# Recurrence stage of an encoder layer: the input projections spread over odd and even turns, the output additions moved ahead on VectorE

## The chip, the cores and the metric

One Trainium2 chip, all 8 cores. Each core computes one sequence of the batch (2048 tokens, width 1024) and nothing passes between the cores. The metric is the device time of the slowest core in microseconds (us). The times of before are the median of 3 runs; the profile is of one further execution, read on its slowest core, core 1. TensorE (PE) shows two clocks in these traces, 1.2 and 2.4 GHz; "granted clock" is the share of the higher one, so 0.50 is 1.2 GHz.

## The reference, cut to what matters

One layer: a mixer (a gated linear recurrence of 4 heads beside differential attention), then cross-attention, then a mixture of experts. The change touches the recurrence alone:

```
u = h @ w_in                       # columns: q, i (v), g, f forward, f backward, ...
q = silu(u_q);  v = u_i            # 4 heads of 128 columns each
f = lb + (1 - lb) * sigmoid(u_f);  k = 1 - f;  log_f = log(f)      # for each direction
# chunks of 64 tokens, for each head and direction:
bcum = cumsum(log_f);  q_in = q*exp(bcum);  k_in = k*exp(-bcum)
o = mask(q_in k_in^T) v  +  q_in S;     S = exp(b_last) * S + k_out^T v
o = rms_norm(o_forward + o_backward) * silu(u_g)
```

## The kernel before, in words

The kernel runs in eight stages behind one another: embedding norm and small projections, differential attention, the recurrence (`hg_*`, lines 636 to 1029), the output projection, cross-attention, its output projection, the router, the experts with the last norm. Between stages every engine waits until PE, ScalarE (ACT) and VectorE (DVE) have drained (`stage_end`), so a stage that ends earlier moves all that follows.

The recurrence has NB = 32 blocks, numbered k: 4 heads, in each 4 blocks of 512 tokens forward (k mod 8 = 0 to 3) and the same 4 backward (k mod 8 = 4 to 7). `hb(k)` gives head, direction, place and token block. A block goes through the engines in a pipeline of turns that is written out by hand: each engine runs a loop over k from -4 to 32, and in turn k it works on several blocks at once, in a fixed order.

- PE (`hg_pe`, L825): `out_hg_pe(k-1)` (L808, 8 small matmuls, outputs of block k-1 into bank 7), `turn_k_pe(k+1)` (4 transposes of k_in), `scores_hg_pe(k+1)` (8 small matmuls), then the first projection of the turn, then `pairs_pe(k+1)` (L798, 4 small matmuls, the increments of the state), then the other projections of the turn.
- ACT (`hg_act`, L906): three exponentials of block k+2 (`exp_act`), the logarithm of block k+3 (`log_f_act`), the copy of the transposed k of block k+1 (`turn_k_act`, L895, which `pairs_pe` waits for), in forward blocks the copy of the outputs of k-1 (`out_hg_act`), and last the projections of the turn (`piece_act`: tanh for f, silu for q and g).
- DVE (`hg_dve`, L1001): `states_dve(k)` (4 steps of the state), `in_dve(k+2)` (q_in, k_in), `mask_dve(k+1)`, `scan_dve(k+3)` (a scan and two small operations), and last, in backward blocks, `out_hg_dve(k-1)` (L993), which adds the outputs of k-1 to those of the forward direction. `out_hg_pe(k)` writes the same bank 7, so it waits for that addition (semaphore s_oa).
- POOL (`hg_pool`, L734): `k_first_pool`, `states_pool(k)` (the states, decayed and rounded, for `out_hg_pe(k)`), and the loads of projection weights, slice by slice into three buffers, each after the last projection that used its buffer. SP loads three constants ahead of the loop.

A projection ("piece", `piece_pe`, L749) is 8 matmuls of 128x512 over a block of 512 tokens, all on line L373, into one of three PSUM banks in rotation; a piece waits until ACT has taken the piece three before it. `turn_pieces(k)` (L664) lists the pieces of a turn. In even turns k it has f of blocks k+4 and k+5, and in every second pair of even turns two q pieces as well: turns 4, 6, 12, 14, ... have four pieces, turns 0, 2, 8, 10, ... two, odd turns none. ACT takes all pieces of a turn at the end of the same turn. The v projections (`v_pe`, 16 times 8 matmuls on L763) run in turn -1, and the g projections in turns 30 to 32.

Of the kernel before, what the change touches and what calls it, by code (L numbers as in the profile page):

```python
# [24 lines left out]
def build():  # L25
# [40 lines left out]
    with st:  # L66
# [53 lines left out]
        def Rb(off, n):  # L120
            return SR[:, off:off + n]
# [4 lines left out]
        def ps4(b):  # L126
            return ps[b].rearrange("p (a c) -> p a c", c=128)
# [498 lines left out]

        NB = 32

        def hb(k):
            u, i = divmod(k, 4)
            hh, di = divmod(u, 2)
            return hh, di, i, (3 - i if di else i)
# [24 lines left out]
        def nsr(k):  # L659

            return 4 * k - (k + 3) // 4


        def turn_pieces(k):  # L664
            out = []
            if k % 2 == 0 and 0 <= k + 4 < NB:
                for n in (k + 4, k + 5):
                    out.append(("f", hb(n)[0], hb(n)[1], hb(n)[3]))
                if (k + 4) % 8 == 0 or (k + 2) % 8 == 0:
                    h, b = ((k + 4) // 8, 0) if (k + 4) % 8 == 0 else ((k + 2) // 8, 2)  # L670
                    out += [("q", h, 0, b), ("q", h, 0, b + 1)]
            if k >= NB - 2:
                n = 5 * (k - NB + 2)
                out += [("g", i // 4, 0, i % 4) for i in range(n, 16 if k == NB else n + 5)]
            return out

        PIECES = [(k, p) for k in range(-4, NB + 1) for p in turn_pieces(k)]
        PFIRST = {}
        for n, (k, p) in enumerate(PIECES):
            PFIRST.setdefault(k, n)  # L680
        SLICES = []
        for _, p in PIECES:
            if p[0:3] not in SLICES:
                SLICES.append(p[0:3])
        SLAST = [max(n for n, (_, p) in enumerate(PIECES) if p[0:3] == s) for s in SLICES]
        PIDX = {p: n for n, (_, p) in enumerate(PIECES)}
        PBANK = (0, 1, 4)

# [23 lines left out]
        def slice_pool(pool, n):  # L712
            c, hh, di = SLICES[n]
            if n >= 3:
                pool.wait_ge(s_pp, SLAST[n - 3] + 1)
            pool.dma_start(out=Rb(7168 + (n % 3) * 1024, 1024), in_=w_hg_d["qvgf".index(c) * 4 + hh + 4 * di]).then_inc(s_hgw[n % 3], 16)
# [17 lines left out]
        def hg_pool(pool):  # L734
            for n in range(3):
                slice_pool(pool, n)
                if n == 1:
                    pool.dma_start(out=Rb(2048, 4096), in_=w_v_d).then_inc(s_hgv, 16)
            for k in range(-4, NB + 1):
                if 0 <= k + 1 < NB and hb(k + 1)[1]:  # L740
# [3 lines left out]
                for n in range(3, len(SLICES)):  # L744
                    if PIECES[SLAST[n - 3]][0] == k:
                        slice_pool(pool, n)
# [10 lines left out]
        def v_pe(pe):  # L757
            pe.wait_ge(s_hgv, 16)
            for tc in range(16):
                if tc >= 4:  # L760
                    pe.wait_ge((s_va, s_vv)[tc % 2], (tc - 4) // 2 + 1)
                for j in range(8):
                    ins = pe.matmul(ps[(2, 3, 5, 6)[tc % 4]], hT[:, j, tc * 128:(tc + 1) * 128], wv4[:, j, :], start=j == 0, stop=j == 7)  # L763
                ins.then_inc(s_vp, 1)
            pe.wait_ge(s_va, 8)
            pe.wait_ge(s_vv, 8)
# [41 lines left out]
        def out_hg_pe(pe, k):  # L808
            hh, di, i, tb = hb(k)
            p = k % 2  # L810
            pe.wait_ge(s_mk, k + 1)
            if k and hb(k - 1)[1]:
                pe.wait_ge(s_oa, adds_before(k))
            elif k:
                pe.wait_ge(s_oc, k - adds_before(k))
            pe.wait_ge(s_sr, nsr(k + 1))
            for m in range(4):
                a = 3 - m if di else m
                inter = m > 0 or i > 0
                ins = pe.matmul(ps4(7)[:, a, :], vh[hh][:, 4 * tb + a, :], att[p][:, a, :], start=True, stop=not inter)  # L820
                if inter:
                    ins = pe.matmul(ps4(7)[:, a, :], Sr[p][:, m, :], q_in[k % 3][:, a * 128:(a + 1) * 128], start=False, stop=True)
            ins.then_inc(s_ou, 1)

        def hg_pe(pe):  # L825
            pe.wait_ge(s_col, 2)
            for k in range(-4, NB + 1):
                if k == -1:
                    v_pe(pe)
                if k >= 1:  # L830
                    out_hg_pe(pe, k - 1)
                if 0 <= k + 1 < NB:
                    turn_k_pe(pe, k + 1)
                    scores_hg_pe(pe, k + 1)
                mine = range(PFIRST.get(k, 0), PFIRST.get(k, 0) + len(turn_pieces(k)))
                for n in mine[:1]:
                    piece_pe(pe, n)
                if 0 <= k + 1 < NB:
                    pairs_pe(pe, k + 1)
                for n in mine[1:]:  # L840
                    piece_pe(pe, n)
            for n in range(16):

                pe.wait_ge(s_sq, n + 1)
                if n >= 4:
                    pe.wait_ge(s_nv, 2 * (n - 4) + 1)
                pe.matmul(ps[(2, 3, 5, 6)[n % 4]], onesR, nsq[n % 4], start=True, stop=True).then_inc(s_ss, 1)
# [24 lines left out]
        def log_f_act(act, k):  # L872
            hh, di, i, tb = hb(k)
            c = di * 4 + hh
            act.wait_ge(s_pa, PIDX[("f", hh, di, tb)] + 1)
            if k >= 2:
# [26 lines left out]
        def tbs(t, tb):  # L903
            return t[:, tb * 512:(tb + 1) * 512]
# [50 lines left out]
        def in_dve(dve, k):  # L955
            hh, di, i, tb = hb(k)
            c = di * 4 + hh
            dve.wait_ge(s_ex, 3 * k + 1)
            dve.wait_ge(s_pa, PIDX[("q", hh, 0, tb)] + 1)
            if k == 0:  # L960
# [9 lines left out]
        def states_dve(dve, k):  # L970
            hh, di, i, tb = hb(k)
            p = k % 2
            dve.wait_ge(s_dd, k + 1)
            dve.wait_ge(s_ex, 3 * k + 2)
            if k:
                dve.wait_ge(s_sr, nsr(k))
            for m in range(4):
                pair = ps4(5 + p)[:, m, :]
                if i == 0 and m == 0:
                    dve.tensor_copy(Zf[p][:, 0, :], pair).then_inc(s_st, 1)  # L980
                    continue
                z = Zf[p][:, m - 1, :] if m else Zf[1 - p][:, 3, :]
                dve.wait_ge(s_st, 4 * k + m)
                dve.scalar_tensor_tensor(Zf[p][:, m, :], z, dec[k % 3][:, m:m + 1], pair, ALU.mult, ALU.add).then_inc(s_st, 1)
# [8 lines left out]
        def out_hg_dve(dve, k):  # L993
            hh, di, i, tb = hb(k)
            if di:
                dst = tbs(catT[:, hh, :], tb)
                dve.wait_ge(s_ou, k + 1)
                dve.wait_ge(s_oc, 4 * (hh + 1))
                dve.tensor_tensor(dst, dst.bitcast(F32), ps[7], ALU.add).then_inc(s_oa, 1)

        def hg_dve(dve):  # L1001
            dve.tensor_scalar(cols[:, 32:40], cols[:, 40:48], -1.0, None, ALU.mult).then_inc(s_col, 1)
            dve.tensor_scalar(k_first[:, :, 0:64], ident[:, None, 0:64].broadcast_to([128, 4, 64]), 0.0, None, ALU.mult).then_inc(s_col, 1)
            dve.memset(ends[1], 0.0).then_inc(s_col, 1)
            dve.wait_ge(s_hgc, 48)
            dve.wait_ge(s_col, 3)
            for k in range(-4, NB + 1):
                if k == -2:
                    for tc in range(1, 16, 2):
                        dve.wait_ge(s_vp, tc + 1)  # L1010
                        dve.tensor_copy(vh012[:, :, tc * 128:(tc + 1) * 128], ps4((2, 3, 5, 6)[tc % 4])[:, 0:3, :])
                        dve.tensor_copy(vh[3][:, tc, :], ps4((2, 3, 5, 6)[tc % 4])[:, 3, :]).then_inc(s_vv, 1)
                if 0 <= k < NB:
                    states_dve(dve, k)
                if 0 <= k + 2 < NB:
                    in_dve(dve, k + 2)
                if 0 <= k + 1 < NB:
                    mask_dve(dve, k + 1)
                if 0 <= k + 3 < NB:
                    scan_dve(dve, k + 3)  # L1020
                if k >= 1:
                    out_hg_dve(dve, k - 1)
            for n in range(16):
                dst = tbs(catT[:, n // 4, :], n % 4)
                dve.wait_ge(s_na, 2 * n + 2)
                dve.tensor_tensor(dst, dst.bitcast(F32), ps[(2, 3, 5, 6)[n % 4]], ALU.mult).then_inc(s_nv, 1)
                dve.wait_ge(s_nv, 2 * n + 1)
                dve.wait_ge(s_pa, PIDX[("g", n // 4, 0, n % 4)] + 1)
                dve.scalar_tensor_tensor(dst, G_t[n], cols[:, 16 + n // 4:17 + n // 4], dst.bitcast(F32), ALU.mult, ALU.mult).then_inc(s_nv, 1)
# [986 lines left out]
```

## Time and profile before

| | us |
|---|---|
| median of 3 runs | 2803.7 (2797.68 to 2895.27) |
| the profiled execution | 2783.5 |
| its span, core 1 | 2781.9 |
| spans of its 8 cores | 2764.4 to 2781.9 |
| recurrence, first projection to first matmul of the norm | 597.8 to 960.8 |

The profiled execution is 20.2 us under the median. A span runs from the first to the last instruction of a core. In the rows, "idle before" or a number in brackets is the time that the engine had been idle when the instruction began, with the one that released it. A row of a timeline begins with its start and its duration in us. Ends of matmuls are modelled, so the time from one start to the next says more than a duration. L numbers are lines of the kernel before.

### The profile page before, as it was taken

The numbers are of one execution on the slowest core, as the hardware profiler recorded it, in microseconds if no ns is written. First come the engines' busy times: TensorE is split into PE (matmuls) and PEld (weight loads), VectorE is DVE, ScalarE is ACT, GpSimd is POOL, SyncE is SP. The second block draws the span as 40 slices with busy tenths as digits, with TensorE's granted clock in tenths as the row PEclk, the third lists the DMA queues.
The fourth block names the chain that finished last, engine by engine and source line by source line (L and its number), as shares of the span: only waits on it lengthen the run. The fifth ranks groups of instructions, "written<-read, shape, count | busy, mean of one in ns | idle before, by whom it ended". The sixth has DMA issues, their size and how long they took to land.

```text
span 2781.9 us, 39621 instructions; the slowest of 8 cores (2764.4 to 2781.9 us)
## 1 busy us (share of the span) xinstructions
PE 2310.5 (83%) x12119; PEld 1846.7 (66%) x12119; DVE 1390.1 (50%) x2556; ACT 904.7 (33%) x1563; POOL 468.3 (17%) x764
## 2 busy tenths in 40 slices
PE   5789998878778879999348898988898999888883
PEld 4644444447767668778337787777787788777761
DVE  5446677635655354246431444444443444444458
ACT  5357777644554445433001111111111111111113
POOL 0000000002332200000002222222222222222214
PEclk9989999878777779999559999999999999999995
DMA  6110000020000223211619999999999999999963
GB/s 210 36 23 12 12 16 4 1 74 8 24 23 16 76 69 99 78 61 69 235 68 308 336 337 335 336 336 336 338 337 334 339 337 338 339 339 335 337 225 121
DMA packets 101586, 504.85 MB, mean 181 GB/s; under 512 B 13173, under 2 KB 14090, under 8 KB 66698
## 3 DMA queue, kind: packets, MB, share of 16 engines
q0 software_dynamic: 87840, 459.68, 51.7%
q1 hardware_dynamic: 13546, 42.64, 4.6%
q8 instruction: 109, 1.79, 0.3%
q14 instruction: 91, 0.75, 0.1%
HBM read 483.40 MB, written 16.78 MB: 180 GB/s over the span
## 4 chain that ended last, share of the span: by engine, by line
PE 56%; DMA 19%; DVE 12%; issue 6%; ACT 4%; POOL 1%; DVEq 1%; SPq 1%; PEld 0%; ACTq 0%; PEldq 0%; POOLq 0%
DMA SR<-w_gate_up 12%; PE psum L1591 10%; PE psum L373 8%; PE psum L1618 5%; PE psum L466 5%; DMA RB<-w_gate_up 5%; PE psum L1073 4%; PE psum L453 3%; PE psum L439 3%; DVE acc L1714 3%; PE psum L1604 3%; PE psum L1567 2%; PE psum L1578 1%; PE psum L222 1%; ACT SR L545 1%
## 5 line engine op out<-in xcount | busy, mean ns | idle before, releaser
L1591 PE MATMUL psum<-RB,SR 128*128 128x256 f32 x3280 | 453.0, 293 | 53.4 <-DMA SR<-w_gate_up 52.4
L1591 PEld LDWEIGHTS psum<-RB,SR 128*128 128x128 f32 x3280 | 428.1, 199 | 86.4 <-issue 80.3
L1700 DVE TENSOR_TENSOR RB<-sgt,psum 128x256 fp32r<-128x256 f32 x256 | 107.8, 421 | 648.9 <-ACT sgt L1653 620.2
L1653 ACT ACTIVATE sgt<-psum 128x256 f32<-128x256 f32 x256 | 98.8, 386 | 890.5 <-PE psum L1591 890.5
L1714 DVE TENSOR_TENSOR acc<-acc,psum 128x512 f32<-128x512 f32 x480 | 307.2, 681 | 1.3 <-PE psum L1618 1.1
L545 ACT ACTIVATE SR<-psum 128x1024 fp32r<-128x1024 f32 x256 | 259.6, 1027 | 115.1 <-PE psum L453 99.1
L1618 PE MATMUL psum<-RB 128*128 128x512 f32 x960 | 269.5, 403 | 11.4 <-DVE RB L1707 11.0
L373 PE MATMUL psum<-RA,SR 128*128 128x512 f32 x896 | 244.8, 429 | 13.9 <-DMA SR<-w_hg 8.5
L1545 POOL DMA_DIRECT2D SR<-w_down x205 | 109.1, 532 | 722.4 <-PE psum L1604 700.3
L1604 PE MATMUL psum<-SR,RB 128*128 128x512 f32 x820 | 221.0, 391 | 0.8 <-DVE RB L1700 0.8
L373 PEld LDWEIGHTS psum<-RA,SR 128*128 128x128 f32 x896 | 185.5, 211 | 54.2 <-issue 14.9
L578 DVE TENSOR_TENSOR zacc<-zacc,SR 128x1024 f32<-128x1024 f32 x160 | 195.9, 1224 | 37.0 <-ACT SR L545 26.3
L466 PE MATMUL psum<-SR,RB 128*128 128x512 f32 x512 | 187.6, 450 | 30.7 <-ACT SR L545 23.7
L1618 PEld LDWEIGHTS psum<-RB 128*128 128x128 f32 x960 | 169.5, 195 | 36.5 <-issue 14.1
L1604 PEld LDWEIGHTS psum<-SR,RB 128*128 128x128 f32 x820 | 154.2, 189 | 35.1 <-issue 1.0
L453 PE MATMUL psum<-SR 64*128 64x512 f32 x512 | 143.2, 524 | 7.9 <-DMA SR<-rotk 7.9
L466 PEld LDWEIGHTS psum<-SR,RB 128*128 128x128 f32 x512 | 92.3, 203 | 81.0 <-issue 72.8
L1660 ACT CAST RB<-psum 128x512 fp32r<-128x512 f32 x64 | 37.6, 588 | 278.3 <-PE psum L1578 278.3
L1591 PE MATMUL psum<-RB 128*128 128x256 f32 x816 | 112.8, 293 | 16.6 <-DMA RB<-w_gate_up 16.4
L1591 PEld LDWEIGHTS psum<-RB 128*128 128x128 f32 x816 | 106.3, 198 | 25.4 <-issue 23.9
L453 PEld LDWEIGHTS psum<-SR 64*128 64x128 f32 x512 | 53.8, 195 | 98.2 <-issue 98.2
L1542 POOL DMA_DIRECT2D SR<-w_gate_up x205 | 111.3, 543 | 18.0 <-PE psum L1591 16.6
(275 smaller groups left out, 3426.5 us busy)
## 6 DMA issues: line engine op xcount, KB each, us to landing
SR<-w_gate_up POOLq DMA_DIRECT2D x205, 1024.0 KB
SR<-w_down POOLq DMA_DIRECT2D x205, 512.0 KB
RB<-w_gate_up POOLq DMA_DIRECT2D x51, 1024.0 KB
RB<-w_down POOLq DMA_DIRECT2D x51, 512.0 KB
x<-x SPq DMA_DIRECT2D x16, 512.0 KB, 4.8
SR<-w_hg POOLq DMA_DIRECT2D x16, 512.0 KB, 4.0
kvw<-w_kv POOLq DMA_DIRECT2D x16, 512.0 KB, 3.6
h<-wos SPq DMA_DIRECT2D x16, 512.0 KB, 2.6
```

Source lines behind the costliest of these rows:

```text
L373: ins = pe.matmul(ps[bank], w[:, j, :], hT[:, j, tb * 512:(tb + 1) * 512], start=j == 0, stop=j == 7)
L453: ins = pe.matmul(ps[2 * (n % 2) + c], k[r, kc * 128:(kc + 1) * 128], q[r, qb * 512:(qb + 1) * 512], start=True, stop=True)
L466: ins = pe.matmul(ps[4 + c], VTM[:, kc, hh * 128:(hh + 1) * 128], e[:, c * 512:(c + 1) * 512], start=kc == 0, stop=kc == 15)
L545: act.activation(E3[n % 4], psum[:, 1024 * (n % 2):1024 * (n % 2) + 1024], AF.Exp, scale=0.125).then_inc(s_de, 1)
L578: dve.tensor_tensor(zr if kc == DZ - 1 else zacc, before, e, ALU.add).then_inc(s_dz, 1)
L1073: ins = pe.matmul(ps[bank], catT[:, k, tok], w[k][:, b * 512:(b + 1) * 512], start=False, stop=k == 7)
L1542: pool.dma_start(out=ring[i][:, 0:2048], in_=wgu_d[ex, fb]).then_inc(s_wgu[i], 16)
L1545: pool.dma_start(out=wd_b[i], in_=wd_d[ex][fb * 128:(fb + 1) * 128, :]).then_inc(s_wd[i], 16)
L1591: ins = pe.matmul(ps[4 + f % 2][:, h * 256:(h + 1) * 256], wgu_b[i][:, h, j, :], xs3[ex % 2][:, j, :], start=j == 0, stop=j == 7)
L1604: ins = pe.matmul(ps[cc * 2 + db], actT[f % 2][:, cc * 128:(cc + 1) * 128], wd_b[i][:, db * 512:(db + 1) * 512], start=fb == 0, stop=fb == 15)
L1618: ins = pe.matmul(ps[6 + db], sel[tc % 2][:, cc, :], cd3[:, cc, db * 512:(db + 1) * 512], start=cc == 0, stop=cc == 1)
L1714: dve.tensor_tensor(a, a, ps[6 + db], ALU.add).then_inc(s_scv, 1)
```

## The change

Three edits, all in the recurrence.

1. `turn_pieces`: an even turn k lists f of k+4 and k+5 and one q piece (turn -4 two): q of head h, block b with 8h + 2b = k + 6. No turn from -2 to 24 lists two q pieces.
2. `turn_emits` (new): PE computes the two f pieces of even turn k in odd turn k-1, the first ahead of `pairs_pe`, the second behind it; the q piece of an even turn runs in that turn ahead of `pairs_pe`. Turns -4 and 30 to 32 keep the old order. ACT still takes all pieces at the end of the turn that lists them.
3. `hg_dve`: `out_hg_dve(k-1)` stands right behind `states_dve(k)`.

```diff
-                if (k + 4) % 8 == 0 or (k + 2) % 8 == 0:
-                    h, b = ((k + 4) // 8, 0) if (k + 4) % 8 == 0 else ((k + 2) // 8, 2)
-                    out += [("q", h, 0, b), ("q", h, 0, b + 1)]
+                h, b = divmod(k + 6, 8)
+                if k == -4:
+                    out.append(("q", 0, 0, 0))
+                if h < 4:
+                    out.append(("q", h, 0, b // 2))
...
+        def turn_emits(k):
+            n0 = PFIRST.get(k, 0)
+            here = list(range(n0, n0 + len(turn_pieces(k))))
+            if k == -4 or k >= NB - 2:
+                return here[:1], here[1:]
+            if k % 2 == 0:
+                return here[2:], []
+            n1 = PFIRST.get(k + 1, 0)
+            ahead = list(range(n1, n1 + len(turn_pieces(k + 1)))) if k + 1 < NB - 2 else []
+            return ahead[:1], ahead[1:2]
...
-                mine = range(PFIRST.get(k, 0), PFIRST.get(k, 0) + len(turn_pieces(k)))
-                for n in mine[:1]:
+                inner, outer = turn_emits(k)
+                for n in inner:
                     piece_pe(pe, n)
                 if 0 <= k + 1 < NB:
                     pairs_pe(pe, k + 1)
-                for n in mine[1:]:
+                for n in outer:
                     piece_pe(pe, n)
...
                 if 0 <= k < NB:
                     states_dve(dve, k)
+                if k >= 1:
+                    out_hg_dve(dve, k - 1)
                 if 0 <= k + 2 < NB:
                     in_dve(dve, k + 2)
...
                     scan_dve(dve, k + 3)
-                if k >= 1:
-                    out_hg_dve(dve, k - 1)
```

## Rows read from the trace of the kernel before

**Rows 1.** Waits, turns 0 to 29: total us, times, longest.

```profile
ACT L858 <- PE psum L373: 51.5, 14, 4.5
...
PE psum L805 <- ACT SR L895: 36.3, 14, 3.1
...
PE psum L820 <- DVE RB L999: 14.0, 7, 2.3
```

**Rows 2.** Windows: turns 0 to 7, turns 24 and 25, turns 26 to 29.

```profile
core 1: us, PE busy (x) PEld busy (x) DVE busy (x) ACT busy (x) POOL busy (x), PEclk, DMA share, GB/s
657.96:731.08 73.12, 58.24 (x287) 52.02 (x288) 45.35 (x90) 41.12 (x68) 27.30 (x40) 0.73 0.08 23
...
880.86:895.82 14.96, 12.02 (x65) 10.94 (x65) 10.58 (x20) 8.29 (x14) 4.80 (x8) 0.73 0.00 1
895.82:923.39 27.57, 23.56 (x112) 21.83 (x113) 20.01 (x40) 13.30 (x24) 14.27 (x22) 0.62 0.07 20
```

**Rows 3.** Windows: turns 12 and 13, and two stretches at a lower clock.

```profile
761.56:783.98 22.42, 17.40 (x81) 15.36 (x81) 11.44 (x23) 11.65 (x20) 7.95 (x13) 0.73 0.00 0
...
741.50:751.50 10.00, 8.21 (x33) 7.47 (x34) 7.58 (x14) 5.05 (x10) 2.26 (x3) 0.54 0.00 1
...
909.78:925.83 16.05, 14.42 (x69) 14.16 (x69) 10.94 (x25) 5.21 (x11) 8.10 (x14) 0.50 0.00 1
```

**Rows 4.** Timeline of PE, from turns 6, 9 to 12 and 14.

```profile
715.45 0.56 PE L805 MATMUL psum<-RB,SR 128*128 128x128 f32 x4
715.85 5.68 PE L373 MATMUL psum<-RA,SR 128*128 128x512 f32 x24
...
738.39 0.33 PE L820 MATMUL psum<-SR,RB 128*128 128x128 f32 x2
...
743.29 1.08 PE L805 MATMUL psum<-RB,SR 128*128 128x128 f32 x4 [2.94 <-ACT SR L895]
744.17 0.41 PE L820 MATMUL psum<-SR,RB 128*128 128x128 f32 x1
...
747.88 3.76 PE L373 MATMUL psum<-RA,SR 128*128 128x512 f32 x8
...
759.13 0.93 PE L805 MATMUL psum<-RB,SR 128*128 128x128 f32 x4 [1.90 <-ACT SR L895]
...
782.24 0.45 PE L820 MATMUL psum<-SR,RB 128*128 128x128 f32 x1 [2.29 <-DVE RB L999]
```

**Rows 5.** Timeline of ACT, turns 12 and 13.

```profile
767.89 1.28 ACT L858 ACT_TABLE_LOAD   x1 [4.03 <-PE psum L373]
...
774.71 0.60 ACT L863 ACTIVATE hgx<-psum 128x512 f32<-128x512 f32 x1 [1.22 <-PE psum L373]
775.33 1.28 ACT L884 ACT_TABLE_LOAD   x1
776.62 0.63 ACT L884 ACTIVATE hgx<-hgx 128x512 f32<-128x512 f32 x1
...
778.49 0.56 ACT L895 CAST SR<-psum 128x512 fp32r<-128x512 f32 x1
```

**Rows 6.** Timeline of DVE, turns 10 and 13.

```profile
744.69 1.70 DVE L984 SCALAR_TENSOR_TENSOR hgn<-hgn,psum 128x128 f32<-128x128 f32 x4
...
777.50 0.75 DVE L964 SCALAR_TENSOR_TENSOR SR<-hgx,cols 128x512 fp32r<-128x512 f32 x1 [6.98 <-ACT hgn L888]
...
781.30 0.68 DVE L999 TENSOR_TENSOR RB<-RB,psum 128x512 fp32r<-128x512 f32 x1
```

**Rows 7.** Timeline of PE, turns -4 to 0.

```profile
597.80 15.07 PE L373 MATMUL psum<-RA,SR 128*128 128x512 f32 x56 [8.46 <-DMA SR<-w_hg]
616.50 3.40 PE L373 MATMUL psum<-RA,SR 128*128 128x512 f32 x8 [3.63 <-ACT hgx L858]
...
657.07 1.09 PE L805 MATMUL psum<-RB,SR 128*128 128x128 f32 x4 [4.62 <-ACT SR L895]
```

**Rows 8.** The page's DMA issues: engine, count, KB each, us to landing.

```profile
SR<-w_hg POOLq DMA_DIRECT2D x16, 512.0 KB, 4.0
```

## Prediction

> **What bounds the kernel now.** I read the waits of the recurrence first, then windows by turns, then the timelines of PE, ACT and DVE side by side. The first view says who is late: ACT sits idle 51.5 us before tanh, at the end of 14 even turns, because the projection that it is to take is not done; PE sits idle 36.3 us before the pairs, until ACT has copied the transposed k; and 14.0 us ahead of the outputs in 7 backward turns, until DVE has added the block before [rows 1]. These are links of one loop: PE late, ACT late, the next turn's exponentials late, the copy of k late, PE idle. The windows give its price. Turns 0 to 25 run from 657.96 to 895.82, 237.9 us or 18.3 us for a pair of an even and an odd turn; PE is busy 58.24 of 73.12 us there at a granted clock of 0.73 [rows 2]. A pair with four projections takes 22.4 us, and in it DVE is busy 11.4 and ACT 11.7 [rows 3]: no engine is full, the order keeps them apart. The clock matters as much as the order. PE idles 2.94 and 1.90 us before the pairs, and what follows runs at half speed [rows 4]; of the ten microseconds from 741.5 on the granted clock is 0.54 [rows 3].
>
> **Prices.** At the full clock a projection costs 5.68 / 3 = 1.9 us, the pairs 0.4 (715.45 to 715.85), and outputs, transposes and scores of a turn 1.95 together (738.39 to 743.29 less the 2.94 idle). At half clock these are 3.6 (3.76 less its modelled tail), 0.9 (743.29 to 744.17) and 3.7 (744.17 to 747.88) [rows 4]. On ACT a table load is 1.28, from the start of the exponentials to that of the copy of k it is 1.87, a take 0.6 [rows 5]. On DVE the four state steps are 1.7, from q_in through k_in, mask and scan to the next piece of work 3.8 (777.50 to 781.30), the addition 0.6 to 0.7 [rows 6].
>
> **The change, part by part.**
>
> *Pieces spread.* The same projections run, now three in each pair of turns: one q in the even turn, two f in the odd one. I walk a pair at the full clock, with time 0 where DVE ends the turn before. ACT, even turn: exponentials from 0.2, copy of k at 2.1 to 2.6, forward copy (same shape) to 3.1, load to 4.4, two tanh and a silu to 6.0. It waits for no projection, as f was done a turn earlier and q leaves PE at 4.2. DVE: 1.7 + 3.8 = 5.5 forward. Odd turn: the load for the exponentials ends at 7.3, q_in follows 0.88 behind their start (776.62 to 777.50, [rows 5, 6]), at 8.2, and DVE ends at 12.0. Backward, the addition comes on top and ACT has no copy: even turn 6.1, odd turn 12.2. PE needs 2 x 1.95 + 2 x 0.4 + 3 x 1.9 = 10.4 of these 12 us, but its copy of k in the odd turn comes at 7.3 + 1.87 + 0.6 and a hand-over of 0.25 (777.25 to 777.50), 10.0, when the first f has been done since 8.4. So one stall of 1.6 us in each pair stays, and it is now the lead that is late: ACT's second table load. At the full clock throughout, a pair takes 12.1 us.
>
> That stall is nearly as long as the 1.90 that went with half clock in turn 11 [rows 4], so I can't count on 12.1. If each pair holds ten microseconds at half clock as now [rows 3], these do 5 us less work; 1.6 of it fills the stall, and the pair takes 12.1 + 5 - 1.6 = 15.5; with something for the wider scores of backward blocks I take 15.7. Against so long a stretch speaks that behind the stall PE now has pairs and then a projection at once, where before came 3.7 us of small matmuls first [rows 4], and that a late pair has no stall and so gives no new cause. I take the middle, 13.9, and keep 12.1 and 15.7 as ends. Sum for 13 pairs: 13 x 13.9 = 180.7, less 237.9 gives -57.2; ends -80.6 and -33.8.
>
> *Start.* q of block 3 leaves the place ahead of the v projections, where PE waited 3.63 us and worked 3.40 for it [rows 7]; the v weights are in use right behind it without a wait of their own. That is -7.0. Two f come into turn -1: one fills the 4.62 us that PE idled there [rows 7], the other, behind the pairs at half clock, costs 3.6. Sum -3.4, ends -7 and 0.
>
> *End.* Turns 26 to 29 hold no projection any more; before, turn 26 had two. They took 27.6 us [rows 2]; by the DVE terms they take 6.0 + 6.0 + 5.5 + 6.0, as the additions no longer stand ahead of PE's outputs. Sum -4.1, ends -6 and -2.
>
> *Additions.* PE's outputs of the next turn wait for the addition of the block before. It moves 3.8 us forward on DVE, so the 2.29 us waits [rows 4] go. Its own wait, for PE's outputs of the same turn, stops DVE's q_in, mask and scan behind it, but q_in waits for the same outputs anyway (its buffer). It delays q_in by 0.6; in odd turns the table load covers that, in even ones it is in the 6.1. Without cover it costs 0.3 us a pair, as half the turns are backward, within the ends.
>
> *Queues and buffers.* POOL loads weight slices at the turn that lists the pieces, so an f slice is needed one turn sooner against its load. The tightest is q, loaded behind turn 8 and used in turn 10: two turns, 12 us, against 4.0 [rows 8]. PSUM: an f waits until the piece three before is taken, the f of two turns earlier, done at 6.0 where PE asks at 6.2. Cost 0, at worst 0.5 a pair. SP's queue is not touched. All later stages begin behind the drain and only move.
>
> Total -57.2 - 3.4 - 4.1 = -64.7, made against the profiled execution: 2783.5 to 2718.8. That execution is 20.2 under the median of the runs, so the median goes from 2803.7 to 2739.
>
> One rule speaks against this sum. In the rows the silu ends at 775.31, the load begins at 775.33, and the exponential at 776.62 [rows 5]: a table switch costs 1.3 us with nothing around it. The Trainium skill's page "ScalarE: Activation LUTs", section "What ACT_TABLE_LOAD costs", puts a switch at about 2.66 us, 1.28 for the load and 1.38 for a drain. By it each pair would be longer by two drains, 2.8 us, and the change would bring some 28 us instead of 65; the trace does not agree, as ACT goes from silu to exponential in 1.3.
>
> **The rivals.**
>
> *DVE and ACT become the bound.* If the half clock hardly comes, pairs take 12.1 to 12.5, -76 to -81 for 13, with start and end -86: 2718. For it: PE would have work for 10.4 of 12.1 us, where it now idles in several places. Against: 1.90 us of idleness was enough before.
>
> *Half clock as long as now in each pair.* 15.7 us, -33.8 - 7.5 = -41: 2762. For it: such stretches came in every pair of the old order, whatever stood in it [rows 3].
>
> *Slower: the clock doesn't rise any more.* In turns 28 and 29, up to the first projection of turn 30, PE had small matmuls alone; it was busy 14.4 of 16 us and yet stayed at 0.50 [rows 3]. If projections scattered one by one no longer raise the clock, PE is the bound at half speed: 2 x 3.7 + 2 x 0.9 + 3 x 3.6 = 20.0. 13 x 20.0 = 260 is 22 more than now, less 4 at the end: 2822. It decides from pairs of 18.9 us on (18.3 + 7.5/13). Against: 10.8 of such a pair's 20.0 us would still be projections, and each projection stretch of the old order ended at the full clock.
>
> *Table switches cost more than their rows*, as a pause that shows where ACT has no waits before it. If each load cost twice its row, 13 x 2 x 1.28 = +33: 2772. Rows speak against.
>
> *It doesn't do what it says*, that is f ahead waits for its bank: margin 0.2 us, and a missed one costs a fraction of a us. No case of its own.
>
> **How the numbers follow.** Forecast (half clock in part of the pairs, 13.0 to 14.8) 0.50, from 2727 to 2751; DVE and ACT bound 0.20; half clock as now 0.22; slower 0.05; table pause 0.03. Predicted 2739. The range goes from the floor of the second case with some us for the scatter of runs, 2710, to the half clock and table cases, 2775; left out are the slower case and the tails. Faster by over 2% (about what a measurement of this kernel can tell from no change) is below 2747.6, pairs under 14.6: 0.38 of the forecast's 0.50 and all of the second case's 0.20, so 0.58. Slower by over 2% would need 2860, which no case reaches: 0.02. The rest, 0.40, is within 2%.
>
> **What the profile after would show.** Right: pairs of turns of 13 to 15 us, all alike, no 22s; ACT's 51.5 us before tanh under 10; no wait of PE's outputs on the addition; v projections right behind seven pieces; PE's wait for the copy of k stays, in odd turns, near 1.6 us each; granted clock over turns 0 to 25 above 0.73, near 0.8. Wrong: a clock at or under 0.73 and PE busy throughout (the half clock cases); pairs near 12 with DVE full (the second); new idle time of ACT or DVE on PE's outputs; anything that changes behind the recurrence beyond its shift.

## The result, and the profile after

| | before | after |
|---|---|---|
| median of the runs, us | 2800.7 (4 runs) | 2714.5 (4 runs) |
| ratio, 95% interval | | 0.969 (0.965 to 0.972) |
| recurrence, first projection to first matmul of the norm, median of the 8 cores | 362.9 | 276.5 |
| of it: up to turn 0; turns 0 to 25; turn 26 to the norm (slowest core) | 60.2; 237.9; 65.0 | 55.9; 163.2; 58.0 |
| experts, first to last gate and up matmul, median of the cores | 1234.6 | 1249.6 |
| the profiled execution | 2783.5 | 2715.7 |

The change is faster by 3.1%, 86 us, and 86 us is what the recurrence lost. The two profiled executions differ by 67.8 alone, because the experts took 15 us longer in the second (19 on the slowest cores); the first experiment asks whether that belongs to the change. One execution below (edit 1 alone, the first time) ran at a lower clock in all stages, and its repeat did so on four cores; only the other four cores of the repeat are used.

Line numbers after are 17 higher from PE's functions on: L875 is tanh (L858 before), L822 the pairs (L805), L837 the outputs (L820), L912 the copy of k (L895), L1016 the addition (L999).

Waits after, turns 0 to 25, core 2 (total us, times, longest), against [rows 1]:

```profile
ACT hgx L901 <- DVE hgx L970: 29.5, 13, 2.5
...
PE psum L822 <- ACT SR L912: 17.5, 13, 1.8
...
DVE SR L981 <- ACT hgn L905: 6.2, 11, 1.1
...
ACT SR L912 <- PE psum L791: 4.0, 3, 1.4
```

ACT's 51.5 us before tanh and the 14.0 us of PE's outputs on the addition are not in the list any more. PE's stall before the pairs stays, once in each of the 13 odd turns, at 17.5 us; over the same turns it was 34.4 before (36.3 over turns 0 to 29). Of these four, the longest is now ACT waiting for DVE's scan. That wait is not new, it was there before over turns 0 to 29:

```profile
ACT hgx L884 <- DVE hgx L953: 32.3, 16, 3.3
```

ACT is done with a turn before DVE is; about once in a pair DVE waits for ACT (third line above, 11 times).

Windows after, core 2: turns 0 to 25, turns 4 and 5, turns 16 and 17, turns 26 to 29, against [rows 2, 3] (columns: stretch, length, busy time of PE, PEld, DVE, ACT, POOL, granted clock, DMA share, GB/s):

```profile
652.83:816.00 163.17, 145.70 (x931) 126.98 (x929) 137.52 (x272) 123.43 (x208) 82.94 (x122) 0.96 0.12 34
...
677.13:689.19 12.06, 10.96 (x74) 9.61 (x73) 10.74 (x22) 9.51 (x17) 7.92 (x11) 1.00 0.00 1
...
750.12:764.02 13.90, 12.14 (x74) 10.44 (x73) 10.98 (x23) 10.51 (x18) 6.87 (x12) 0.88 0.14 39
816.00:837.24 21.24, 16.69 (x98) 16.42 (x97) 18.03 (x35) 12.48 (x22) 10.80 (x17) 0.64 0.09 25
```

PE's work there has become one projection more, the q that left the start (931 matmul records, 923 before). It takes 145.7 us of 163.2 at a clock of 0.96, before 189.5 of 237.9 at 0.73 (core 1):

```profile
657.96:895.82 237.86, 189.50 (x923) 169.06 (x923) 143.80 (x278) 127.82 (x210) 82.67 (x121) 0.73 0.07 21
```

Pairs of 15 and 22 us have mostly become pairs of 12.0 to 12.3; a few, two to four on each core, take 13.6 to 14.1 (turns 16 and 17 here, at 0.88). DVE is busy 137.5 of 163.2.

Timelines after, core 2 (start, duration, idle before in brackets): PE in turns 4, 5 and 17, ACT in turns 4 and 5, DVE at the ends of turns 3 and 5:

```profile
678.40 2.09 PE L373 MATMUL psum<-RA,SR 128*128 128x512 f32 x8
680.33 0.56 PE L822 MATMUL psum<-RB,SR 128*128 128x128 f32 x4
...
682.78 2.09 PE L373 MATMUL psum<-RA,SR 128*128 128x512 f32 x8
685.97 0.64 PE L822 MATMUL psum<-RB,SR 128*128 128x128 f32 x4 [1.10 <-ACT SR L912]
686.44 2.06 PE L373 MATMUL psum<-RA,SR 128*128 128x512 f32 x8
...
759.21 0.63 PE L822 MATMUL psum<-RB,SR 128*128 128x128 f32 x4 [1.76 <-ACT SR L912]
759.68 3.15 PE L373 MATMUL psum<-RA,SR 128*128 128x512 f32 x8
```

```profile
679.12 1.28 ACT L875 ACT_TABLE_LOAD   x1
680.41 1.08 ACT L875 ACTIVATE hgx<-psum 128x512 f32<-128x512 f32 x2
681.38 0.60 ACT L880 ACTIVATE hgx<-psum 128x512 f32<-128x512 f32 x1
682.00 1.28 ACT L901 ACT_TABLE_LOAD   x1
683.30 0.63 ACT L901 ACTIVATE hgx<-hgx 128x512 f32<-128x512 f32 x1
...
685.16 0.56 ACT L912 CAST SR<-psum 128x512 fp32r<-128x512 f32 x1
```

```profile
675.62 0.42 DVE L970 TENSOR_TENSOR hgx<-hgx,hgn 128x256 f32<-128x256 f32 x1
...
687.63 0.42 DVE L970 TENSOR_TENSOR hgx<-hgx,hgn 128x256 f32<-128x256 f32 x1
```

This is the pair that the prediction walked. DVE ends turn 3 at 676.04, which is time 0. ACT's second table load begins at 682.00, 5.96 behind it (walk: 5.5 backward, 6.0 forward; this turn still copies a forward block's outputs); the copy of k at 685.16, 9.1 (9.2); the pairs at 685.97, 9.9 (10.0); DVE ends turn 5 at 688.05, 12.0 (12.2). In the odd turn PE has done its first f and waits for the copy of k, which is late by the second table load. ACT goes from tanh to silu without a pause, as all pieces wait for it.

PE at the start, core 2, against [rows 7]:

```profile
596.97 14.33 PE L373 MATMUL psum<-RA,SR 128*128 128x512 f32 x56 [8.60 <-DMA SR<-w_hg]
611.13 29.17 PE L780 MATMUL psum<-SR,RA 128*128 128x512 f32 x128
```

The v projections follow seven pieces without a gap; the wait of 3.63 and the eighth piece are gone from there.

### The profile page after: what moved, and what is told of

It reads as the page before. It is cut to its first block, busy times and chain, and to the rows that moved or that the text cites. A ratio compares the mean times of both kernels' runs of the same rounds, so it can differ in the third digit from the quotient of the medians.

```text
span 2714.1 us, 39621 instructions; the slowest of 8 cores (2690.9 to 2714.1 us)
## 1 busy us (share of the span) xinstructions
PE 2261.3 (83%) x12119; PEld 1798.9 (66%) x12119; DVE 1385.4 (51%) x2556; ACT 897.7 (33%) x1563; POOL 468.0 (17%) x764
## 4 chain that ended last, share of the span: by engine, by line
PE 51%; DMA 22%; DVE 13%; issue 7%; ACT 5%; POOL 1%; DVEq 1%; SPq 1%; ACTq 0%; PEld 0%; PEldq 0%; POOLq 0%
DMA SR<-w_gate_up 18%; PE psum L1608 10%; PE psum L373 5%; PE psum L1635 5%; PE psum L466 4%; PE psum L1090 4%; PE psum L439 3%; PE psum L453 3%; DVE acc L1731 3%; PE psum L1621 3%; DMA RB<-w_gate_up 2%; PE psum L1584 2%; PE psum L222 1%; ACT SR L545 1%; PE psum L1595 1%
## 5 line engine op out<-in xcount | busy, mean ns | idle before, releaser
L1635 PE MATMUL psum<-RB 128*128 128x512 f32 x960 | 270.4, 404 | 11.2 <-DVE RB L1724 10.3
L373 PE MATMUL psum<-RA,SR 128*128 128x512 f32 x896 | 229.8, 407 | 10.4 <-DMA SR<-w_hg 8.6
L373 PEld LDWEIGHTS psum<-RA,SR 128*128 128x128 f32 x896 | 171.2, 196 | 45.7 <-issue 11.1
L1635 PEld LDWEIGHTS psum<-RB 128*128 128x128 f32 x960 | 170.7, 197 | 36.2 <-issue 13.9
```

The source lines that it names most:

```text
L373: ins = pe.matmul(ps[bank], w[:, j, :], hT[:, j, tb * 512:(tb + 1) * 512], start=j == 0, stop=j == 7)
L1635: ins = pe.matmul(ps[6 + db], sel[tc % 2][:, cc, :], cd3[:, cc, db * 512:(db + 1) * 512], start=cc == 0, stop=cc == 1)
```

## The experiments

In all of them the recurrence is read from first projection to first matmul of the norm, on each of the eight cores; the medians of the cores stand below. Two executions of the same kernel agree in it within 1 us (362.9 and 362.3 before, 276.5 and 277.5 after), while the whole time scatters more. A pair is two turns, from the transposes of one even turn to those of the next.

**Does the change cost the experts 15 us?** The kernel before, unchanged, and later the changed kernel, unchanged.

> The kernel before, profiled once more. In the first two profiles the recurrence (first projection to first matmul of the norm) is 363.0 us before and 277.0 after, 86 less, but the executions differ by only 67.8: the experts stage (first to last gate/up matmul, slowest core) is 1234.3 before and 1253.3 after. Theory: that is scatter of the weight transfers between executions; then this run shows some 1240 to 1255 in the experts stage and an execution near 2797. Rival: the change costs the experts stage some 15 us; then 1234 again and an execution near 2783.

Measured: experts 1236.0, execution 2784.1. That is the rival's number, and yet the rival falls: three other kernels on the same chip, which hold edits 1 and 2 (two of them edit 3 as well), had 1231.2, 1233.4 and 1235.1 there. On a second chip, kernels with and without the f a turn ahead had 1242.5 to 1243.2.

> The changed kernel once more, beside the next one. Recurrence 275 to 279 as in its first profile. Its experts stage was 1249.6 (median of the cores) there and 1231 to 1243 in six other executions, four of them with the change; if that is scatter, this run lies in between or below, and if it belongs to the change as it is, it shows 1249 again.

Measured on a third chip: recurrence 277.5, experts 1242.9, ratio to before 0.965 (0.954 to 0.976). On that chip the kernel with edit 1 alone had 1244.9. So the experts' time goes with the chip and the execution, 1231 to 1250, and not with the change; the profiled execution of after had drawn a long one (the chips of the first two profiles are not on record). What makes that scatter was not tried.

**Edit 3 undone.**

```diff
-                if k >= 1:
-                    out_hg_dve(dve, k - 1)
                 if 0 <= k + 2 < NB:
                     in_dve(dve, k + 2)
...
                     scan_dve(dve, k + 3)
+                if k >= 1:
+                    out_hg_dve(dve, k - 1)
```

> The changed kernel with the additions of backward blocks back at the end of DVE's turn; the rest stays. Theory: in the new order the wait of PE's outputs on the addition lies where PE has room, as the pair is set by DVE and ACT; recurrence 276 to 280, ratio to the changed kernel 1.000 to 1.002. Rival: the 14.0 us of waits on the addition come back; recurrence 286 to 290, half a per cent slower than the changed kernel.

Measured: recurrence 284.8, 8.3 more than the change, ratio to before 0.971 (0.961 to 0.982). My theory falls, and the rival's number is not reached either; in the whole time, 8 us are not resolved by these runs. Waits and windows, core 3 (turns 0 to 25; turns 6 and 7; turns 12 and 13):

```profile
PE psum L837 <- DVE RB L1016: 9.4, 8, 1.8
PE psum L822 <- ACT SR L912: 7.7, 7, 1.2
```

```profile
643.17:813.64 170.47, 151.91 (x931) 132.48 (x929) 139.34 (x272) 124.73 (x209) 85.57 (x122) 0.93 0.11 32
679.52:692.00 12.48, 10.98 (x74) 9.57 (x74) 11.29 (x22) 9.11 (x16) 5.23 (x9) 1.00 0.15 43
719.41:732.16 12.75, 11.21 (x74) 9.53 (x73) 10.82 (x22) 10.20 (x18) 7.91 (x11) 1.00 0.00 1
```

Part of PE's stall moves from the pairs to the outputs. At the full clock a backward pair takes 12.5 to 12.7 instead of 12.1 to 12.3, so PE had little room; and more pairs follow a fall of the clock, 13.5 to 15.5 long. Turns 0 to 25 cost 5.5 us of the 8.3, the end 2.6.

**Edit 3 alone**, on the kernel before.

> The kernel before with edit 3 alone (additions behind the states). The additions put back into the changed kernel cost the recurrence 8.3 us (284.8 against 276.5, median of the cores). Theory: in the old order the 14.0 us of waits stand on the path in all 7 cases, so the recurrence goes from 362.3 to 348 to 352. Rival: the later stalls and the clock take back what is won; 358 to 363.

Measured: 349.0, as the theory had it; ratio 0.994 (0.991 to 0.997), the pairs of 22 us are 19 to 20. In the old order the gain, 13.9, is the 14.0 us of waits: they were on the path, in full.

**Edit 1 alone**, on the kernel before.

> The kernel before with edit 1 alone: one q in each even turn, all pieces of a turn still in that turn, additions late. Theory: ACT still waits for projections of its own turn, so pairs of 15 and 22 us become pairs of 18 to 19 and the recurrence stays at 358 to 366. Rival: evenness itself is what counts; 330 to 345.

> Edit 1 alone once more: its first execution ran at a lower clock in every stage (mean 0.78 to 0.79; the part between recurrence and experts took 557 us where all others took 498), so it says little. As before: recurrence 358 to 366 if what counts is that ACT waits for projections of its own turn; 330 to 345 if evenness itself counts. The first execution's least disturbed cores had 361.

Measured on the four undisturbed cores of the second execution: 349.6 to 351.1, between the two expectations. 7 of its 12 us are the start (53.3 instead of 60.6), where the eighth piece left PE's way. The pairs are 16 and 20 us, 18.0 on the mean against 18.2 on those four cores, so evenness alone wins next to nothing there: ACT still waits 42.0 us before tanh, core 0, turns 0 to 25:

```profile
ACT L860 <- PE psum L373: 42.0, 13, 4.5
```

**Edits 2 and 3 with the old lists of q.**

```diff
-                h, b = divmod(k + 6, 8)
-                if k == -4:
-                    out.append(("q", 0, 0, 0))
-                if h < 4:
-                    out.append(("q", h, 0, b // 2))
+                if (k + 4) % 8 == 0 or (k + 2) % 8 == 0:
+                    h, b = ((k + 4) // 8, 0) if (k + 4) % 8 == 0 else ((k + 2) // 8, 2)
+                    out += [("q", h, 0, b), ("q", h, 0, b + 1)]
...
-                return here[2:], []
+                return here[2:3], here[3:]
```

> The changed kernel with the old lists of q (two q in every second pair of even turns, none in the others; in the even turn one q ahead of the pairs, one behind), f a turn ahead and additions early. Theory: what counts is that ACT no longer waits for f; pairs without q near 12, pairs with two q 13 to 14.5, recurrence 280 to 290. Rival: without evenness PE idles in the pairs without q, the clock falls each time, and two q then run at half speed; recurrence 300 to 320.

Measured: 300.7, the rival's edge, ratio 0.978 (0.965 to 0.990). So 62 of the 86 us come without edit 1. Of the 24 that are missing, 7 are the start and 17 lie in turns 0 to 25. Two pairs, core 5, turns 6 and 7 with two q, 8 and 9 with none:

```profile
700.16:713.74 13.58, 12.68 (x82) 11.01 (x82) 11.21 (x23) 9.44 (x17) 5.08 (x10) 1.00 0.28 78
713.74:729.23 15.49, 11.68 (x66) 10.16 (x65) 11.41 (x23) 10.22 (x17) 7.12 (x11) 0.79 0.01 2
```

The pair with less work is the longer one. With 66 matmul records in it, PE idles longer before the pairs, and the clock falls to 0.79; the pair with two q runs at 1.00 and is bound by PE, 12.7 of 13.6. The next pair, also without q, took 11.7 at 0.99, so the fall does not come each time. The rival was wrong on where the half clock is: in the first pair without q itself, not in the pairs with q.

**Is it PE's clock?** Less work for PE: half of the sum left out in the first f of odd turns. `half_pe(pe, n, js)`, here and below, issues the matmuls js of projection n; its lines are not shown.

```diff
                 for n in inner:
-                    piece_pe(pe, n)
+                    if k % 2 and 0 <= k:
+                        half_pe(pe, n, range(4))
+                    else:
+                        piece_pe(pe, n)
```

> The changed kernel with the first f of each odd turn from 1 on cut to 4 of its 8 matmuls (the other half of the sum is left out): PE has 0.95 us less to do in each pair, and its stall ahead of the pairs grows from some 1.2 to 2.1 us. Theory of the clock: half clock comes in most pairs, and the recurrence gets longer with less work, 285 to 305, mean granted clock there under 0.85. Rival, PE's clock doesn't matter since ACT and DVE set the pair: 275 to 277.

Measured: 291.2, 14.7 us more for 13 half projections less, clock of turns 0 to 25 between 0.86 and 0.88 on the eight cores. The theory of the clock holds (the fall was a little smaller than it said), the rival's 276 doesn't. PE in turn 5 and the windows of turns 0 to 25, core 0:

```profile
682.15 1.19 PE L782 MATMUL psum<-RA,SR 128*128 128x512 f32 x4
685.22 0.92 PE L834 MATMUL psum<-RB,SR 128*128 128x128 f32 x4 [1.88 <-ACT SR L927]
685.94 3.40 PE L373 MATMUL psum<-RA,SR 128*128 128x512 f32 x8
```

```profile
649.20:826.72 177.52, 149.50 (x879) 130.33 (x877) 137.66 (x270) 123.68 (x207) 74.88 (x120) 0.87 0.11 31
```

The stall of turn 5 is 1.88 instead of 1.10, and the f behind it takes 3.40 instead of 2.06: most of it runs at 1.2 GHz in place of 2.4.

**Is it ACT's tables and DVE?** Tanh and silu of f and q left out for copies, so that no table is switched.

```diff
-                act.activation(T_t[k % 4], src, AF.Tanh, scale=0.5).then_inc(s_pa, 1)
+                act.activation(T_t[k % 4], src, AF.Copy, scale=0.0).then_inc(s_pa, 1)
...
-                act.activation(Q_t[(4 * hh + tb) % 6], src, AF.Silu).then_inc(s_pa, 1)
+                act.activation(Q_t[(4 * hh + tb) % 6], src, AF.Copy).then_inc(s_pa, 1)
```

> The changed kernel with tanh and silu of f and q left out (a copy in their place, f times 0), so that ACT switches no table between turns 0 and 26; durations of the takes stay. Theory, table load in the odd forward turns, DVE in the backward ones: forward pairs 10.9 to 11.3, backward 12.0 to 12.3 as now, recurrence 266 to 271. Rival, the loads are the lead in all pairs: all near 11, 260 to 264. Rival, PE's clock: nothing moves.

Measured: 265.3, just below the theory's span. Windows, core 1: turns 0 to 25, turns 10 and 11, turns 14 and 15:

```profile
636.39:788.54 152.15, 140.47 (x931) 122.51 (x929) 138.06 (x274) 89.08 (x183) 89.34 (x121) 1.00 0.13 36
694.60:705.91 11.31, 10.87 (x74) 9.51 (x74) 10.14 (x20) 6.94 (x15) 7.38 (x10) 1.00 0.16 49
717.50:729.56 12.06, 10.86 (x74) 9.50 (x74) 11.02 (x23) 6.42 (x13) 5.22 (x8) 1.00 0.17 46
```

Seven pairs are at 11.2 to 11.6 and six at 12.1 to 12.2. The six are not the backward ones: turns 4, 12 and 20 (backward) shorten, turns 8, 16 and 24 (forward) are among the six. What they have in common is an addition on DVE in their even turn. DVE's own rows are clearer, since PE's windows shift against them. In the change, DVE waits for the exponentials behind the second table load in nearly every odd turn. Turns 5 and 9 of after, core 2, the first with an addition, the second without:

```profile
684.17 0.75 DVE L981 SCALAR_TENSOR_TENSOR SR<-hgx,cols 128x512 fp32r<-128x512 f32 x1 [0.28 <-ACT hgn L905]
...
708.73 0.78 DVE L981 SCALAR_TENSOR_TENSOR SR<-hgx,cols 128x512 fp32r<-128x512 f32 x1 [0.69 <-ACT hgn L905]
```

With an addition that wait is 0.09 to 0.37 us, without one mostly 0.69. Without switches it is gone, and DVE sets every pair. From one even turn's first state step to the next one's, a pair takes 11.2 to 11.7 with at most one addition and 12.1 with two (core 1); in the change, from turn 2 on, it is 11.9 to 12.3 where the clock does not fall, and 12.6 in turns 22 and 23. So the second load leads by what an addition doesn't cover, as the walk had it, and by little in turns with one. The clock is 1.00 on this core, 0.98 to 1.00 on the eight, with shorter stalls: PE waits 11.5 us before the pairs, in the change 17.5.

**Two versions beyond the change.** First, the second f of odd turns cut in two around the pairs.

```diff
+                odd = k % 2 and len(outer) == 1
...
+                if odd:
+                    half_pe(pe, outer[0], range(4))
                 if 0 <= k + 1 < NB:
                     pairs_pe(pe, k + 1)
+                if odd:
+                    half_pe(pe, outer[0], range(4, 8))
+                    outer = []
```

> The changed kernel with the second f of odd turns cut in two: matmuls 0 to 3 ahead of the pairs, 4 to 7 behind them, no work added. Theory of the clock: the stall ahead of the pairs shrinks from some 1.2 to 0.3 us, the few pairs of turns at 13.6 to 14.1 us (two to four a core, after a fall of the clock) go to 12.2, and the recurrence ends 4 to 6 us sooner (270 to 273). Rival, table loads on ACT and DVE alone set the pairs: nothing moves, 275 to 278 with the same number of slow pairs.

Measured: 274.2, ratio to before 0.963 (0.954 to 0.972); a gain of 2.3 us in the recurrence, half of what I expected (1.7 at the start and 2.4 in turns 0 to 25, less 1.7 at the end), and the reason was wrong. The stalls did not shrink: 1.10, 1.41 and 1.75 us in turns 5, 7 and 9, core 0, as in the change (1.10, 1.39 and 1.76, core 2). Work pulled ahead of the stall only makes PE begin the next turn earlier. In a loop with period P and one stall, the stall is P less PE's work, wherever it lies; that is why less work (above) lengthened it, and a shorter period (no switches) shortened it. The slow pairs are 12.7 to 13.5 instead of 13.6 to 14.1. Then the g projections:

```diff
+            if NB - 5 <= k < NB - 2:
+                return [PFIRST[NB - 2] + k - NB + 5], []
+            if k == NB - 2:
+                return [], here[3:]
             if k == -4 or k >= NB - 2:
                 return here[:1], here[1:]
```

> The changed kernel with the second f of odd turns cut in two around the pairs, and the first three g projections on PE in turns 27, 28 and 29, one each, ahead of the pairs (ACT takes them in turn 30 as before). Turns 26 to 29 have no projection otherwise, and from turn 30 on PE is the bound with 16 of them. Theory: three projections of 1.9 us leave that end and PE enters it at the higher clock: from turn 26 to the norm 59.9 becomes 51 to 54 us, recurrence 274.2 becomes 266 to 269, ratio to the changed kernel 0.996 to 0.998. Rival: the end waits for something else (ACT's takes wait for the last k_in), and it stays at 58 to 60.

Measured: 268.1, from turn 26 to the norm 53.8 to 54.4, at the upper edge of the theory's span; ratio to before 0.963 (0.955 to 0.971). Beside the changed kernel on the same chip it ran 2693.6 to 2701.5 us, that one 2700.2 to 2705.2. It is the fastest recurrence of the study that computes everything, 9.4 us below the change there; the gain in the whole time, 7 us or 0.3% by the medians, is at the edge of what these runs resolve.

| recurrence, us | edit 1 | edit 2 | edit 3 | |
|---|---|---|---|---|
| before, first and second execution | | | | 362.9, 362.3 |
| edit 1 alone (four cores) | x | | | 350.5 |
| edit 3 alone | | | x | 349.0 |
| edits 2 and 3 | | x | x | 300.7 |
| edits 1 and 2 | x | x | | 284.8 |
| all three, first and second execution | x | x | x | 276.5, 277.5 |

Edit 2 alone, and edits 1 and 3 together, were not run.

## Why the prediction came out as it did

The range held and the direction was right, at 2739 foreseen against 2714.5. The time is that of the rival in which DVE and ACT are the bound (2718), and not the forecast's own. So are the signs: pairs of 12.0 to 12.3 and not of 13 to 15, a clock of 0.96 to 0.98 over turns 0 to 25 and not near 0.8, and DVE busy 137.5 us of 163.2.

- *Order.* Right. ACT's wait for f before tanh is gone, and the walk of a pair at the full clock fits the timelines within 0.2 us at each place, and its sum of 12.0 to 12.2 fits pairs of 12.0 to 12.3. That the second table load and DVE set these is shown by DVE's waits behind that load and by the kernel without switches, in which they are gone.
- *Half clock: the term that was mis-sized.* I took the middle between no half clock and ten microseconds of it in each pair, 13.9, that is 1.8 us a pair or 23 us. Measured were 12.5 (162.5 / 13, median of the cores), 0.4 a pair or 5 us. Two things were off. The walk took forward scores and a stall of 1.6 us in each pair. It is 1.69 to 1.77 in turns 9, 17, 23 and 25 (core 2), and in the others from turn 3 on 1.06 to 1.40. In each of those others at least one turn has the wider scores of a backward block (0.9 us of PE's time instead of 0.7; so has turn 23's pair, which is longer), and behind none of them did f slow down. And a fall cost one f and the outputs behind it (759.68 to 763.79; 0.88 over 13.9 us is 3.3 us at half clock), not ten microseconds. The argument that a projection right behind the stall would shorten it was in the text, and I gave it too little weight; no run tests it by itself. That the clock was the right thing to fear is shown by the kernel with half an f less.
- *Start and end.* -4.3 against -3.4 foreseen; turns 26 to 29 take 21.2 instead of 27.6 [rows 2], -6.3 against -4.1. Turns 26 and 27 took 11.1 us where I had 12.0, turns 28 and 29 10.2 where I had 11.5; why they are shorter than the DVE terms was not tried.
- *Additions.* Right that they would not wait for anything new, and that PE's waits on them would go. I did not price them by themselves. When an experiment asked, I expected nothing from them in the new order, and they are worth 8 us. As I read it, PE's 10.4 to 10.9 us of work in a pair of 12.1 leave no room for a wait at a second place.
- *Table switches.* The rows after repeat it: silu ends at 681.98, the load begins at 682.00, the exponential at 683.30. The Trainium skill's page "ScalarE: Activation LUTs", section "What ACT_TABLE_LOAD costs", counts a drain of 1.38 us on top; no run here shows it at this place.
- *The sum against the median.* I moved the sum from the profiled execution to the median by their difference of 20 us. That held for the medians, which differ by 86.2, as the recurrences do by 86.4. The two profiled executions differ by 67.8 alone, close to the 64.7 of my sum (2715.7 against 2718.8), but that is luck: the experts' longer time hid 19 us of the gain.
- *A reading.* PE's 58.24 of 73.12 us in the first part of the prediction are those of turns 0 to 7; over turns 0 to 25 it was busy 189.50 of 237.86.

## What to carry to other kernels

In a software pipeline written out by hand, walk one period with measured durations, engine by engine, for the order as it will be; that gave the floor of this change to 0.2 us, while the busy shares gave nothing. A stall left in such a loop is period less work. Here moving half a projection ahead of it left it as it was, less work made it longer, and only a shorter period made it shorter. Price a term that has two ends, such as a clock that may fall or not, by the stalls of each kind of period and not by the middle.

## What the runs showed of the hardware

- TensorE's clock after a stall before the pairs, all cores: in both executions of the changed kernel no stall of up to 1.43 us was followed by half clock; of the 67 of 1.67 to 1.78 us 45 were and 22 not (turn 9, core 2: 1.76 and full clock; turn 17: 1.76 and f in 3.15 us). In the old order (1.87 to 3.11 us) all 104 were, in the kernel with half an f 88 of 104. In the other kernels some of 1.4 to 1.6 us, before the pairs or before the outputs, were, and with the old lists of q some of 2.0 to 2.4 were not. What decides between stalls of the same length stays open.
- Less work can take longer: 13 half projections fewer cost 14.7 us, and a pair with two projections fewer was 1.9 us longer than its neighbour (15.49 against 13.58).
- The experts' stage, which the change doesn't touch, took 1231 to 1250 us (median of the cores) over the executions read here: 1231 to 1236 on one chip, 1242 to 1245 on two others, whichever kernel ran.
